# Query projection of an expert layer: groups mixed into the expert steps, its norm applied in two places, six weight halves in a region of their own

## What was changed

The query groups 0 to 2 stay ahead of the expert steps; the halves of groups 3 to 7 are put between the slots of the first steps of the first token half, two halves in each step, and the scores of heads 2 to 7 follow in the same way. The loops over these steps are written out for the first token half. The first routing runs with no weight split between its pieces until its indices are written. Six query halves (7 to 12 of the layer) are loaded while the branches and the output projection run, into a region of the arena that attention has left; the three after them go into the three slots. The next layer's first halves wait until the gathers of the layer before have landed, and Pool's wait on the last weights goes. The norm is taken apart: the rows are multiplied by the gain as each output group is added, three of four blocks of transposes stand between the halves of the output projection and the fourth in the first query half; the factor of each row goes onto the scores as they are copied and into the scale of the gelu. The warming matmuls ahead of the queries go.

```diff
-KEYED = STEPS + 2
+PQ_FIRST = 3
+PQ_MIXED = PH - PQ_FIRST
+PQ_HELD = range(2 * PQ_FIRST + 1, 2 * PQ_FIRST + 1 + 2 * SLOTS)
+HELD_TURNS = len(PQ_HELD) // SLOTS
+KEYED = PH + 3
...
-        pqT, c0 = carve(arena, 0, 16, S)
+        pqT, c0 = carve(arena, 0, 3 * 2, S)
         SC, c0 = carve(arena, c0, KEYED, 2, NKEY)
...
-        DIAG, _ = carve(arena, c0 + 5 * TOPK, RING, P)
+        DIAG, c0 = carve(arena, c0 + 5 * TOPK, RING, P)
+        HELD, _ = carve(arena, c0, len(PQ_HELD), HW)
...
+        def held(n):
+
+            q = (n - L_HALF) % L_HALVES - 2 * LG_PQ
+            return q - PQ_HELD[0] if n >= L_HALF and q in PQ_HELD else None
+
+        def raw(n):
+
+            return W[:, n % SLOTS, :] if held(n) is None else HELD[:, held(n), :]
+
         def split_hi(act, n, at=0):
             per = 0 if isinstance(at, int) else at.landed
             base = 0 if isinstance(at, int) else at.halves
-            act.wait_ge(w_landed[n % SLOTS], per + 16 * (n // SLOTS + 1))
+            if held(n) is None:
+                late = HELD_TURNS if n > L_HALF + 2 * LG_PQ + PQ_HELD[-1] else 0
+                act.wait_ge(w_landed[n % SLOTS], per + 16 * (n // SLOTS + 1 - late))
+            else:
+                act.wait_ge(held_landed[held(n)], at.layer * 16 + 16)
             if n >= SLOTS:
                 act.wait_ge(half_done, base + n - SLOTS + 1)
-            nc.scalar.activation(WH[:, n % SLOTS, :], W[:, n % SLOTS, :], ACT.Copy).then_inc(w_hi, 1)
+            nc.scalar.activation(WH[:, n % SLOTS, :], raw(n), ACT.Copy).then_inc(w_hi, 1)
 
         def split_lo(dve, n, at=0):
             base = 0 if isinstance(at, int) else at.halves
             dve.wait_ge(w_hi, base + n + 1)
-            nc.vector.tensor_tensor(WL[:, n % SLOTS, :], W[:, n % SLOTS, :], WH[:, n % SLOTS, :], ALU.subtract).then_inc(w_lo, 1)
+            nc.vector.tensor_tensor(WL[:, n % SLOTS, :], raw(n), WH[:, n % SLOTS, :], ALU.subtract).then_inc(w_lo, 1)
...
+        def turned_pe(pe, nm, l, g):
+
+            pe.wait_ge(nm.hn, 4 * l + g + 1)
+            for c in (2 * g, 2 * g + 1):
+                for t in range(TT):
+                    ins = nc.tensor.transpose(ps[:, c * S + t * P:c * S + (t + 1) * P], HN[:, t, c * P:(c + 1) * P], ident)
+            ins.then_inc(nm.xp, 1)
...
+                if turned and n in (4, 5, 6):
+                    turned_pe(pe, turned, l, n - 4)
...
+            def reload(n):
+
+                last = n - SLOTS
+                while held(last) is not None:
+                    last -= SLOTS
+                sp.wait_ge(w_lo, last + 1)
+                sp.dma_start(W[:, n % SLOTS, :], wstream[n]).then_inc(w_landed[n % SLOTS], 16)
...
+                l, local = (n - L_HALF) // L_HALVES, (n - L_HALF) % L_HALVES
+                if held(n) is not None:
+                    continue
+                if n >= L_HALF + L_HALVES and local < SLOTS:
+                    sp.wait_ge(g_landed[RING - 1], l * USES * 16)
+                reload(n)
+                e = local - 2 * LG_BR - 2 * SLOTS
+                if n >= L_HALF and 0 <= e < len(PQ_HELD):
+                    sp.wait_ge(lpT_taken, l * L_FILLS + batches2[-1].values + 1)
+                    sp.dma_start(HELD[:, e, :], wstream[L_HALF + l * L_HALVES + 2 * LG_PQ + PQ_HELD[e]]).then_inc(held_landed[e], 16)
...
-                                if (b, c, r) == (0, 0, 2):
-                                    for n in range(L_HALF + L_HALVES - SLOTS, L_HALF + L_HALVES):
-                                        wait_alone(pool, w_landed[n % SLOTS], At(l, L_HALVES).landed + 16 * (n // SLOTS + 1), pool_passed)
                                 wait_alone(pool, slot_used[r], use + 1, pool_passed)
...
-                wo_pe(pe, (lproj_taken, l * N2 + L_PROJ + L_GATE), G_LAYER + LG_WO, l, at)
-
-                keep_warm(pe, 7)
-                norm_pe(pe, n_peer, l)
+                wo_pe(pe, (lproj_taken, l * N2 + L_PROJ + L_GATE), G_LAYER + LG_WO, l, at, turned=n_peer)
...
+                def normed(c):
+
+                    if c == 4:
+                        turned_pe(pe, n_peer, l, 3)
+                    if c % 2 == 0:
+                        pe.wait_ge(n_peer.hT, l * 4 + c // 2 + 1)
+
+                def pq_free(j):
+
                     if j >= 2:
                         pe.wait_ge(lproj_taken, l * N2 + L_PROJ + L_GATE + j - 1)
-                    group_fm(pe, G_LAYER + LG_PQ + j, 6 + j % 2, at, also=(
-                        lambda c: c % 2 or pe.wait_ge(n_peer.hT, l * 4 + c // 2 + 1)) if j == 0 else None)
+
+                for j in range(PQ_FIRST):
+                    pq_free(j)
+                    group_fm(pe, G_LAYER + LG_PQ + j, 6 + j % 2, at, also=normed if j == 0 else None)
                     if j != 1:
                         key_scores(max(j - 1, 0))
-                key_scores(PH - 1)
-                for t in range(TT):
+
+                def slot(t, use, r):
+
+                    pe.wait_ge(diag_ready, use * RING + r + 1)
+                    for h in range(2):
+                        ins = nc.tensor.matmul(bank(2 * t + h), DIAG[:, r, :], ring[:, r, D + h * 512:D + (h + 1) * 512],
+                                               start=False, stop=False)
+                    ins.then_inc(slot_used[r], 1)
+
+                def opened(t):
+
                     for h in range(2):
                         nc.tensor.matmul(bank(2 * t + h), ZERO[:, 0:P], ZERO[:, :], start=True, stop=False)
-                    with pe.Fori(0, PH * PASSES) as i:
-                        use = l * USES + i + t * PH * PASSES
-                        for r in range(RING):
-                            pe.wait_ge(diag_ready, use * RING + r + 1)
-                            for h in range(2):
-                                ins = nc.tensor.matmul(bank(2 * t + h), DIAG[:, r, :], ring[:, r, D + h * 512:D + (h + 1) * 512],
-                                                       start=False, stop=False)
-                            ins.then_inc(slot_used[r], 1)
+
+                def closed(t):
+
                     for h in range(2):
                         ins = nc.tensor.matmul(bank(2 * t + h), ZERO[:, 0:P], ZERO[:, :], start=False, stop=True)
                     ins.then_inc(acc_ready, 1)
+
+                opened(0)
+                for k in range(PH):
+                    j = PQ_FIRST + k
+                    for c in range(PASSES):
+                        for r in range(RING):
+                            slot(0, l * USES + k * PASSES + c, r)
+                            if (c, r) == (0, 1) and k + 2 < PH:
+                                key_scores(k + 2)
+                            if r == 3 and j < PH:
+                                if c == 0:
+                                    pq_free(j)
+                                half_fm(pe, G_LAYER * 2 + 2 * (LG_PQ + j) + c, 6 + j % 2, c, at)
+                closed(0)
...
+                wo_halves = at.halves + L_HALF + 2 * LG_WO
+                for n in range(2 * WO - 2):
+                    split_hi(act, L_HALF + 2 * LG_WO + n + SLOTS, at)
+                    if n == 3:
+                        root_table(303)
+                for b in range(4):
+                    if b in (0, 2):
+                        act.wait_ge(half_done, wo_halves + 2 * WO - 1 + b // 2)
+                    act.wait_ge(n_peer.xp, 4 * l + b + 1)
+                    nc.scalar.activation(two(FH, b), bank(b), ACT.Copy).then_inc(n_peer.hi, 1)
+                    if b == 1:
+                        split_hi(act, L_HALF + 2 * LG_PQ + 1, at)
+                split_hi(act, L_HALF + 2 * LG_PQ + 2, at)
                 act.wait_ge(x_ready, l * 3 + 2 * TT + 1)
-                norm_act(act, n_peer, stream, l, first=EARLY_D)
-                norm_act_hi(act, n_peer, l, None)
+                for t in range(TT):
+                    ins = nc.scalar.activation(Y[:, t, :], X[:, t, :], ACT.Square, accum_out=ssq[:, t:t + 1])
+                ins.then_inc(n_peer.sq, 1)
+                act.wait_ge(n_peer.var, l + 1)
+                nc.scalar.activation(std, ssq, ACT.Sqrt).then_inc(n_peer.std, 1)
...
+                    act.wait_ge(n_peer.rstd, l + 1)
+                    for t in range(TT):
+                        ins = nc.scalar.activation(SC[:, h if t else PH + h % 3, :, :].rearrange("p s n -> p (s n)"),
+                                                   bank(4 + h % 2)[:, t * 2 * NKEY:(t + 1) * 2 * NKEY], ACT.Copy, scale=rstd[:, t:t + 1])
+                    ins.then_inc(sc_ready, 1)
...
+                for j in range(PQ_FIRST):
+                    hi_query(2 * j + SLOTS)
+                    take_query(j)
+                    hi_query(2 * j + 1 + SLOTS)
+                    if j == 1:
+                        gate_exp(0)
+                    else:
                         take_scores(max(j - 1, 0))
...
+                            nc.scalar.activation(ga[:, r:r + 1], hd[:, r:r + 1], ACT.Gelu, scale=rstd[:, t:t + 1]).then_inc(gelu_ready, 1)
...
```

(155 more changed lines are left out.)

33 lines of the change are left out of this document (12 added, 21 removed).

## The computation

```python
def rms_norm_2(x, g):
    y = xf * lax.rsqrt(jnp.mean(xf * xf, axis=-1, keepdims=True) + EPS)
    return (y * g.astype(jnp.float32)).astype(x.dtype)

def chunk(xc):                      # 128 tokens; half = 128
    q = (xc @ w_query).reshape(PEER_CHUNK, PEER_HEADS, 2, half)
    s = jnp.einsum('thpk,pnk->thpn', q, sub_keys).astype(jnp.float32)
    sv, si = lax.top_k(s, PEER_TOPK)
    cand = (sv[:, :, 0, :, None] + sv[:, :, 1, None, :]).reshape(...)
    cidx = (si[:, :, 0, :, None] * PEER_N_KEYS + si[:, :, 1, None, :]).reshape(...)
    top_s, sel = lax.top_k(cand, PEER_TOPK)
    eidx = jnp.take_along_axis(cidx, sel, axis=-1)
    g = jax.nn.softmax(top_s, axis=-1)
    u = expert_down[eidx]
    vv = expert_up[eidx]
    act = jax.nn.gelu(jnp.einsum('td,thkd->thk', xc, u), approximate=False)
    return jnp.einsum('thk,thkd->td', (g * act).astype(x.dtype), vv)

for l in range(DEPTH_2):
    x = x + token_mixer(rms_norm_2(x, norm_mix[l]), ...)      # ends with merged @ w_out
    x = x + peer_ffn(rms_norm_2(x, norm_ffn[l]), w_query[l], ...)
```

## The kernel as it stood

| | |
|---|---|
| time, median of 3 runs | 2379.32 us |
| profiled execution: time, span | 2377.03 us, 2375.2 us |
| TensorE matmul busy | 2068.1 us (87%) |
| VectorE busy | 1636.3 us (69%) |
| ScalarE busy | 1109.4 us (47%) |
| expert gathers: bytes, count | 540.05 MB, 512 |
| chain that ended last: the gathers' DMA, TensorE | 30%, 43% |
| granted TensorE clock over the span | 0.987 |

### Its profile

The page is one execution under the profiler, slowest core; times in us unless marked ns, Lnnn a source line. Parts: engine busy times, 40 slices in busy tenths (PEclk is TensorE's granted clock), DMA queues, the critical chain, the costliest instruction groups (busy, mean ns, idle before and its releaser), DMA issues.

```text
span 2375.2 us, 32519 instructions
## 1 busy us (share of the span) xinstructions
PE 2068.1 (87%) x10218; PEld 1357.9 (57%) x10218; DVE 1636.3 (69%) x3305; ACT 1109.4 (47%) x2526; POOL 825.2 (35%) x562
## 2 busy tenths in 40 slices
PE   8998999999999988787877787999987878778787
PEld 7998899998998932222222223999842222222222
DVE  3555777776765677777777776776577777777776
ACT  4454455555554444444444444454444444444443
POOL 0000011100100156665656562010056566656663
PEclk9999999999999999999999999999999999999999
DMA  6434466655434599999999997534399999999998
GB/s 245 151 116 129 131 195 201 205 184 201 159 102 151 178 422 422 422 422 422 422 421 422 422 422 305 177 117 132 125 399 422 422 422 422 422 421 422 422 422 344
DMA packets 120406, 710.27 MB, mean 299 GB/s; under 512 B 14080, under 2 KB 14208, under 8 KB 54016
## 3 DMA queue, kind: packets, MB, share of 16 engines
q0 software_dynamic: 75264, 540.05, 54.9%
q1 hardware_dynamic: 43616, 158.53, 20.4%
q10 hardware_dynamic: 1440, 10.54, 1.2%
HBM read 708.02 MB, written 4.19 MB: 300 GB/s over the span
## 4 chain that ended last, share of the span: by engine, by line
PE 43%; DMA 31%; issue 7%; ACT 6%; DVE 6%; POOL 6%; POOLq 0%; ACTq 0%; DVEq 0%; SPq 0%
DMA work<-in_experts,expert_idx 30%; PE ps L450 11%; PE ps L451 11%; PE ps L452 11%; POOL work L934 6%; PE ps L1076 5%; DVE work L1593 2%; PE ps L581 2%; PE ps L559 1%; PE ps L549 1%; DVE weights_lo L435 1%; ACT arena L1303 1%; ACT L1298 1%; ACT small L1300 1%; ACT L1267 1%
## 5 line engine op out<-in xcount | busy, mean ns | idle before, releaser
L1076 PE MATMUL ps<-work,arena 128*128 128x512 f32 x2048 | 1011.9, 626 | 255.5 <-ACT arena L1303 255.5
L934 POOL DMA_INDIRECT work<-in_experts,expert_idx x512 | 779.9, 1523 | 825.3 <-issue 540.7
L1076 PEld LDWEIGHTS ps<-work,arena 128*128 128x128 f32 x2048 | 364.0, 193 | 901.8 <-ACT arena L1303 608.5
L1593 DVE CUSTOM_DVE_ANT_0 work<-h_norm,work 128x1024 f32<-128x1024 f32 x512 | 630.3, 1231 | 336.7 <-DMA work<-in_experts,expert_idx 332.0
L435 DVE TENSOR_TENSOR weights_lo<-weights,weights_hi 128x1024 fp32r<-128x1024 f32 x298 | 369.6, 1245 | 222.7 <-ACT weights_hi L430 213.6
L430 ACT ACTIVATE weights_hi<-weights 128x1024 fp32r<-128x1024 f32 x298 | 314.2, 1056 | 361.6 <-PE ps L452 326.5
L450 PE MATMUL ps<-feat_hi,weights_hi 128*128 128x256 f32 x1576 | 453.7, 288 | 10.1 <-DVE weights_lo L435 7.1
L451 PE MATMUL ps<-feat_lo,weights_hi 128*128 128x256 f32 x1576 | 448.2, 284 | 0.0
L452 PE MATMUL ps<-feat_hi,weights_lo 128*128 128x256 f32 x1576 | 448.1, 284 | 0.0
L1298 ACT ACTIVATE small<-small 128x1 f32<-128x1 f32 x512 | 103.7, 202 | 666.5 <-DVE small L1593 665.8
L450 PEld LDWEIGHTS ps<-feat_hi,weights_hi 128*128 128x128 f32 x1576 | 304.1, 193 | 14.7 <-DVE weights_lo L435 7.2
(11 more groups left out here) (174 smaller groups left out, 1727.8 us busy)
## 6 DMA issues: line engine op xcount, KB each, us to landing
weights<-in_wstream SPq DMA_DIRECT2D x298, 512.0 KB, 3.6
work<-in_experts,expert_idx POOLq DMA_INDIRECT x512, 14.7
na_rows<-in_rpb POOLq DMA_DIRECT2D x32, 96.0 KB, 4.0
arena<-na_rows ACTq DMA_DIRECT2D x2, 1536.0 KB, 10.1
params<-in_par ACTq DMA_DIRECT2D x2, 1476.0 KB, 6.9
arena<-in_bias ACTq DMA_DIRECT2D x1, 2560.0 KB, 13.9
params<-in_par ACTq DMA_DIRECT2D x1, 1156.0 KB, 5.7
result<-x SPq DMA_DIRECT2D x1, 1024.0 KB, 4.0
```

Of the source, the lines that this page charges most:

```text
L934: nc.gpsimd.indirect_dma_start(ring[:, r, :], None, experts, bass.IndirectOffsetOnAxis(ap=EIDX[:, b, c * RING + r:c * RING + r + 1], axis= ...
L1076: ins = nc.tensor.matmul(bank(2 * t + h), DIAG[:, r, :], ring[:, r, D + h * 512:D + (h + 1) * 512], start=False, stop=False)
L1593: nc.vector.tensor_tensor_reduce(ring[:, r, 0:D], HN[:, t, :], ring[:, r, 0:D], 1.0, 0.0, ALU.mult, ALU.add, hd[:, r:r + 1]).then_inc(dots ...
```

## Measured

Change in run time: -1.8%.

The changed kernel takes 2337.53 us (median of four runs, 2332.34 to 2339.55) against 2379.67 us before: 42.1 us less, a ratio of 0.9819 with a 95% interval of 0.98 to 0.9837.

A forecast was written before the change was run, and what follows sets the result against it. The prediction took the expert gathers (DMA share 1.01 at 422 GB/s) as the bound, so only time ahead of the stream could be won: 28 us a layer, 56 in all, 2379 - 56 = 2323 us, range 2307 to 2343.

The forecast's parts named there:

- The routing, 21 us a layer: First routing ahead of the expert gathers: with only one query group and its scores before it, some 21 us go.
- The norm, 7 us a layer: Between output projection and first query product, 10.3 us: squares and root leave the path, some 3 us stay, 7 saved.
- Pool's wait on the last weights, taken out for 2 us a layer: At the start of the gathers, before the third dot product: Pool no longer waits for the last weights, perhaps 2 us.
- Work put into the projection, 2 us a layer lost: In the output projection: extra VectorE work and waits may cost 2 us.
- The six halves loaded under the mixer, taken as free: Six weight halves arrive under the mixer, where 740 to 766 us shows DMA at 0.52; no cost in the sum.
- Written-out code: In the expert steps: unrolled code arriving through a full DMA, counted only in the slower ending at 2384 us.
- the adverse case: Expert steps: ring fails to cover halves between slots, twenty give back 58 us; with unrolled code 2384 us; slower, chance 0.04.
- The ring covers a half put between the slots: Expert steps: eight slots, 19.9 us of gathers, cover each half of 24 products, about 2.9 us, put between slots.

## Review

### Why the prediction was right in its course and 14 us too high in its gain

The main cause of the gain: the first routing no longer alternates with ten weight splits that TensorE's query groups pace, so the gathers' indices are ready 21.0 us sooner in each layer (10.00 us of routing instead of 31.03), and the query groups that were left run beside a stream of gathers that is limited by DMA (share 1.01). With the norm alone put back as it was, the kernel took 2350.45 us, 28.3 us under the kernel before; the norm brought the other 12.9 us. That VectorE's new order, the routing in one piece, is not enough by itself was shown by making it the only change (with Pool's wait taken out): indices at 798.11 us instead of 815.86, but a ring of eight slots that nobody frees, Pool waiting 38.65 us, and 2395.65 us in all. The mixing with the old order was not run.

Point by point, the forecast being 56 us and the measurement 42.1:

- **The routing, 21 us a layer.** Forecast from its own pieces of about 10 us; measured 21.0 in both layers. Right.
- **The norm, 7 us a layer.** Measured 6.1 and 7.4 in the trace, and 12.9 us in all by putting it back. Right.
- **Pool's wait on the last weights, taken out for 2 us a layer.** Wrong: there was no such wait to take out. In the kernel before, Pool issued the third gather 0.30 us behind the end of the second in both layers, no later than the gathers around it.

The second and the third gather of layer 0 in Pool's timeline before:

```profile
819.55 0.97 POOL L934 DMA_INDIRECT work<-in_experts,expert_idx  x1 [0.30 <-issue]
820.83 1.59 POOL L934 DMA_INDIRECT work<-in_experts,expert_idx  x1 [0.30 <-issue]
```

The 15.1 us from the indices to the third dot product, from which the 2 us were read, were mostly VectorE's own work: its first dot product began 10.0 us after the indices, behind the routing of the second head, and the third waited 0.79 us for its gather. In the changed kernel the way from the indices to the steady stream takes 1.2 and 3.0 us more than before. Its last three weight halves now arrive there, beside the gathers, which the sum had at nothing. DMA queues of that stretch in layer 1, after and then before (packets, MB, share):

```profile
q0 software_dynamic: 1940, 14.19, 84.1%
q1 hardware_dynamic: 432, 1.57, 9.7%
```

```profile
q0 software_dynamic: 1978, 14.50, 90.3%
```

The kernel before loads no weights there; 1.57 MB at 422 GB/s are 3.7 us, as an estimate. In layer 0 it moved the same 1.57 MB in this stretch, the next layer's first halves, and the loss is 1.2 us. The trace shows a new wait of TensorE there, too: it has done two groups, and the low parts for the third are written only after the routing.

Waits and clock of TensorE in the changed kernel: its timeline, then stretches of 3 us (busy time of PE, PEld, DVE, ACT, POOL, granted clock, DMA share, GB/s).

```profile
792.62 0.58 PE L469 MATMUL ps<-feat_hi,weights_hi 128*128 128x256 f32 x1 [6.69 <-DVE weights_lo L454]
```

```profile
785.00:788.00 3.00, 0.93 (x8) 0.72 (x7) 2.79 (x11) 2.02 (x3) 0.00 (x0) 1.00 0.00 0
788.00:791.00 3.00, 0.00 (x0) 0.00 (x0) 2.83 (x12) 1.20 (x3) 0.00 (x0) 0.54 0.00 0
791.00:794.00 3.00, 1.38 (x6) 1.38 (x7) 2.93 (x7) 0.00 (x0) 1.42 (x1) 0.50 0.12 33
794.00:797.00 3.00, 3.00 (x16) 3.00 (x15) 1.17 (x2) 0.00 (x0) 2.39 (x3) 0.50 0.86 284
797.00:800.00 3.00, 3.00 (x22) 3.00 (x21) 0.76 (x1) 1.06 (x1) 2.14 (x3) 0.76 0.98 321
```

The Trainium skill, "TensorE: Matmul & The Clock Gate" (Part 1), has an idle array at 1.2 GHz and a busy one at 2.4 GHz. The trace agrees, 0.50 behind the wait and 1.00 before it. The gathers did not run dry by this wait: eight were issued by 803.8 us, and from 797 to 825 us the DMA share is 1.01. What the wait costs by itself was not run.

- **Work put into the projection, 2 us a layer lost.** It lost nothing: 16.54 us from the first to the last addition, against 17.05.
- **The six halves loaded under the mixer, taken as free.** Nearly right, but read from the wrong stretch. The forecast took a DMA share of 0.52 in the projection (740 to 766 us), but the loads are issued in the branches before it, from 728.20 to 741.48 us, where a needed half then lands in 6.1 us instead of 3.7. By the instructions before and behind them they cost 0.6 us in layer 0 and 0.3 in layer 1. The region that they are loaded into pays: with these six halves brought through the three slots while the gathers run, the kernel took 2346.97 us, 9.4 us more.
- **What no term of the sum held: TensorE's clock ahead of the projection.** The projection's first addition comes 3.0 us late in each layer. In layer 0, 1.3 us of that are there by 650 us and 1.2 come between 719 and 725 us, with a granted clock of 0.66 and 0.77 where the kernel before has 1.00. Both lie ahead of the first load into that region, at 728.20 us, and so ahead of any work that the change moves. In the kernel that had VectorE's order alone, which is the kernel before up to the routing, this addition came 2.1 us late as well (753.11 against 750.97 us). So most of this loss in layer 0 is not shown to be a price of the change. In layer 1, 1.3 us come at the turn of the layer loop and 1.2 at the same place as in layer 0.

The warming matmuls at the turn of the loop, in TensorE's timeline, after and then before:

```profile
1451.80 7.15 PE L396 MATMUL ps<-zero 128*128 128x512 bf16 x20 [4.20 <-issue]
```

```profile
1468.93 4.48 PE L390 MATMUL ps<-zero 128*128 128x512 bf16 x20 [1.81 <-issue]
```

After 4.20 us of idling the same twenty matmuls take 7.15 us instead of 4.48. Why TensorE idles longer there, with no wait that the profile shows, and whether it was the change, stays open. With the six halves brought through the slots it idled 3.10 us and took 4.48 us; but with VectorE's order alone, where they come through the slots too, the twenty matmuls took 6.15 us:

```profile
1480.64 6.15 PE L390 MATMUL ps<-zero 128*128 128x512 bf16 x20 [2.15 <-issue]
```

- **Written-out code, named only in the adverse case and worth some 3 us there.** This is the largest term that the sum lacked. With nothing but the steps written out, the kernel before took 2387.20 us, 8.5 us more, and its stream of gathers slipped by about 1 us behind each of the 59th, 84th and 107th picks of a layer, as the changed kernel's does, while the DMA share stays at 1.01. The trace of the changed kernel gives 3.8 and 5.0 us a layer for the whole stretch. The Trainium skill, "Runtime: NRT & Kernel Launch" (Instruction fetch mechanics), calls the cost of crossing a code block mostly hidden. Here, with 22 more packets of code beside gathers at a DMA share of 1.01, writing the steps out cost 8.5 us, and the measurement decides.
- **The ring covers a half put between the slots.** Right. In the written-out steps the DMA share stays at 1.01 although in five of the steps a half of 24 products stands behind two of the sixteen slots; the adverse case of 58 us given back didn't come.

The terms of the trace add up to 37.5 us, against the 37.4 between the profiled executions: 42.0 for routing, 13.5 for the norm and 1.0 in the projection are won, 6.0 ahead of the projection, 4.2 at the start of the stream and 8.8 in the written-out steps are given back. Of these the forecast had nothing for the 6.0 and the 8.8, and a gain of 4 in place of the 4.2; a loss of 4 that it had for the projection did not come.

### What to carry to other kernels

Where a stream is limited by DMA, look for the chain that lets it start, and move out of it whatever only some later step needs; then check that the ring's slots also come free in that order, for early indices with nobody to free the slots made this kernel slower. A loop beside a full DMA is worth keeping where it can be: writing its steps out cost 8.5 us here. Before a wait is counted as a gain, look for it in the trace: Pool's wait on the last weights was not there. After moving work, look where an engine now stands still, and whether anything is late by it: eight gathers already issued covered 6.69 us of TensorE's.

### What was not expected of the hardware

Loading code showed as lost gather time: 22 more packets of code in the whole kernel with its steps written out and nothing else changed (62 and 46 against 54 and 32) go with 8.5 us, although they carry only 0.26 MB more; at 422 GB/s that would be 0.6 us. The traces show where. From the 13th dot product of a layer on, 25 distances between dot products are longer than 3.05 us, 3 of them in the kernel before, 11 in the one with its steps written out and 11 in the changed kernel, and in every one of them a packet of code starts. The DMA queues from the 84th to the 85th dot product of the changed kernel, layer 0 (q14 is one of the two that load code; packets, MB, share):

```profile
q0 software_dynamic: 201, 1.47, 100.8%
q14 instruction: 1, 0.01, 0.6%
```

Not every packet of code does this: 36 of them lie in these parts of the changed kernel's two layers. Each gather waits for all of its packets, so one held up at a single DMA engine may hold up the gather. Beside the packet of code shown, one packet of the gathers took 968 ns where the others took at most 322; but the traces do not tell the DMA engines apart, and this stays a guess.

TensorE at half clock in the first slots (2.07 us for two of the accumulating products at 810.19 us) didn't slow the stream in layer 0: the DMA share there is 1.01 to 1.02 from 803 to 818 us, and eight gathers had been issued by then.
